# Three stages at the end of a two-block network on one Trainium2 core: the branches join the block of the projection behind them

## The chip, the core and the metric

The kernel runs on one core of one Trainium2 chip, as one program in one launch. The metric is the device time of one execution in microseconds (us); lower is better. Everything is float32 at the interface; matrix products run on TensorE, elementwise work on VectorE (DVE), ScalarE (ACT) and GpSimd (POOL), and SyncE (SP) issues most transfers.

## What is computed

Two network blocks in a row, on 1024 tokens of width 1024. The change touches only the end of the second block (with 16 meta tokens ahead, so 1040 tokens). Cut to that, the reference is:

```python
o_a = hgrn2_mixer(q, fl + b_f[l], iv, og, lb_all[l], head_norm_g[l])   # (1040, 512)
o_b = pool_mixer(pin, w_pool[l], pool_scale[l])                        # (1040, 512)
mix = jax.nn.sigmoid(ga) * (o_a @ w_branch_a[l]) + jax.nn.sigmoid(gb) * (o_b @ w_branch_b[l])
h = h + mix @ w_out[l]
z = rmsnorm(h, norm2_g[l])
u, v = jnp.split(z @ w_up[l], 2, axis=-1)
u = causal_dwconv(u, conv_w[l], conv_b[l])
h = h + (jax.nn.silu(u) * v) @ w_down[l]
```

Here `w_branch_a` and `w_branch_b` are 512x1024, `w_out` is 1024x1024, `w_up` is 1024x5632 and `w_down` 2816x1024.

## The kernel before

Every matrix product is made of three: each operand x is split into hi, its rounding to the type fp32r, and lo = x - hi, and TensorE adds hi*hi, lo*hi and hi*lo in PSUM. A weight therefore goes through four steps: SP issues the load into a buffer `raw`, ACT copies it to `w_hi`, POOL subtracts to give `w_lo`, TensorE multiplies.

The program is a row of blocks. In a block each engine works through its own list in order; at the end of a block the engines meet at a barrier. `clear_semaphores` clears all semaphores used so far and holds a second meeting. The blocks are: `first` (norm, projections, recurrence of the first network block), then a clearing; `middle` (first output projection, first feed-forward, mixer of the second block); then straight behind it `branches`, a block of its own; then a clearing; then `ending` (second output projection and second feed-forward). The stages of one block are run one behind the other on each engine by `run`.

**`branches` (L3320 to L3424).** It makes `mix`, transposed (features in partitions, 1040 tokens in columns), in 8 chunks n of 128 features. First the mixer's results `mixed_oa` and `mixed_ob` are split: ACT makes four hi pieces of oa and four of ob (L3393), DVE the lo pieces (L3409). For each chunk SP loads 128 columns of both branch weights into one half of `raw` (L3348) and the two gates' logits from DRAM (L3353), for two chunks ahead; ACT splits the weights (L3385) and takes the sigmoid of the gates (L3389); POOL makes `w_lo` (L3360). TensorE multiplies in two halves, 36 products of 348 or 344 columns for branch a into `out[0]` and 36 for branch b into `out[1]` (L3375). DVE multiplies each half with its gate straight from PSUM (L3417, L3418), adds the two (L3421); ACT makes `mix_hi` (L3402, the tile `blk_hi`) and DVE `mix_lo` (L3423, `blk_lo`). TensorE waits for `gated` before it writes a half again.

**`project_and_norm` with the tag `wout2` (L1725 to L1937).** TensorE multiplies `mix` with `w_out`. SP loads the 8 row blocks of `w_out` into three `raw` buffers (L1780), ACT makes `w_hi` (L1873), POOL `w_lo` (L1803). Token tiles 0 and 1 are computed together, block after block of the weight as it comes ready: 12 products of 512 columns for each block, 96 in all (L1816). Then each further tile takes 48 products by itself (the third of them is the meta tile with 16 rows). DVE adds the residual `tokens_x` (L1924), which SP has loaded from DRAM (L1781, L1787), ACT sums squares (L1858), DVE scales with `wout_gains` (L1930), TensorE transposes, and the split tiles go back to `blk_hi` and `blk_lo`. The feed-forward `ffn2` follows in the same block, and TensorE starts its first products before the last tile is turned.

Memory: the results `mixed_ob` and `mixed_oa` lie from byte 196064 of each partition on (`MIXED`), and `tokens_x` from 196576 (`TOKENS`) in the same place; the branches' buffers and those of `wout2` both begin at `STAGE`, so they overlap, which the barrier between the blocks makes safe. PSUM has eight banks: the branches use six of them, `wout2` all eight.

The loop that sets TensorE's order in the branches:

```python
for n in range(KD):
    pe.wait_ge(w_lo_ready, n + 1)
    for b, (hi, lo) in enumerate((oa, ob)):
        if n:
            pe.wait_ge(gated, 2 * (n - 1) + b + 1)
        ...
```

Of the kernel before, what the change touches and what calls it, by code (L numbers as in the profile page):

```python
# [187 lines left out]
Quarter0 = namedtuple("Quarter0", "load gpsimd tensor scalar vector")  # L188
FirstUp = namedtuple("FirstUp", "first_load second_load first_hi first_lo first_dense second_dense")
# [405 lines left out]
RAWS = 3  # L595
GN_EPS = 64e-5
# [1128 lines left out]
def project_and_norm(nc, tag, w, hi, lo, x, ident, gain, x_src, following, post_gain=None, x_dst=None,  # L1725
                     meta_src=None, sources=None):
# [6 lines left out]
    with Scope(nc, tag, at=STAGE1 if sources else STAGE) as s:  # L1733
        w_hi = s.sb("w_hi", [P, KD, D], F32R)
        w_lo = s.sb("w_lo", [P, KD, D], F32R)
        raw = s.sb("raw", [P, RAWS, D])
        sums, std, inv = (s.sb(n, [P, 2 * tiles]) for n in ("sums", "std", "inv"))
        eps = s.sb("eps", [P, 1])
        normed = s.sb("normed", [P, 2, D])
# [5 lines left out]
        out = [s.ps(f"out{e}", [P, 2, 512]) for e in range(2)]  # L1745
        turned = [s.ps(f"turned{e}", [P, KD, P]) for e in range(2)]
# [52 lines left out]

        def gpsimd(pool):  # L1800
            for n, k in enumerate(order):
                pool.wait_ge(w_hi_ready, n + 1)
                nc.gpsimd.tensor_tensor(w_lo[:, k, :], raw[:, n % RAWS, :], w_hi[:, k, :], ALU.subtract).then_inc(  # L1803
                    w_lo_ready, 1)
# [7 lines left out]
        def tensor(pe):  # L1812
            def product(i, k):
                for part, (a, b) in enumerate(((hi, w_hi), (lo, w_hi), (hi, w_lo))):
                    for h in range(2):
                        mm = nc.tensor.matmul(bank(i)[0:rows(i), h, :], a[:, k, columns(i)],  # L1816
                                              b[:, k, 512 * h:512 * h + 512],
# [14 lines left out]
            for n, k in enumerate(order):  # L1832
# [3 lines left out]
                last = [product(i, k) for i in range(2)]  # L1836
# [18 lines left out]
        def scalar(act):  # L1855
# [13 lines left out]
            for n, k in enumerate(order):  # L1869
                if sources:  # L1870
                    nc.scalar.activation(hi[:, k, :], sources[k], ACT.Copy).then_inc(src_hi_ready, 1)
                act.wait_ge(raw_landed[n % RAWS], 16 * (n // RAWS + 1))
                nc.scalar.activation(w_hi[:, k, :], raw[:, n % RAWS, :], ACT.Copy).then_inc(w_hi_ready, 1)  # L1873
# [15 lines left out]
        def vector(dve):  # L1889
# [12 lines left out]

            vec.memset(eps[:], RMS_EPS).then_inc(eps_ready, 1)
# [7 lines left out]
            for i in range(tiles):  # L1911
                if i == 2:
                    dve.wait_ge(x_landed, 32 if meta is not None else 16)
# [23 lines left out]
    return Stage(sync, gpsimd, tensor, scalar, vector)  # L1937
# [1382 lines left out]
def branches(nc, ins, proj, oa_full, ob_full, mix_hi, mix_lo):  # L3320

    w = [ins["w_branch_a_2"][0], ins["w_branch_b_2"][0]]
    with Scope(nc, "branch", at=STAGE) as s:
        raw = s.sb("raw", [P, 2, KD, P])
        w_hi, w_lo = (s.sb(n, [P, 2, KD, P], F32R) for n in ("w_hi", "w_lo"))
        gates = s.sb("gates", [P, 2, 2, T2])
        out = [s.ps(f"out{e}", [P, 3, 512]) for e in range(2)]
        w_landed = [s.sem(f"w_landed{e}") for e in range(2)]
        gates_landed = [s.sem(f"gates_landed{e}") for e in range(2)]
        gates_active = s.sem("gates_active")  # L3330
        o_hi_ready, o_lo_ready, w_hi_ready, w_lo_ready = (
            s.sem(n) for n in ("o_hi_ready", "o_lo_ready", "w_hi_ready", "w_lo_ready"))
        product_ready, gated, mixed, mix_hi_ready, mix_lo_ready = (
            s.sem(n) for n in ("product_ready", "gated", "mixed", "mix_hi_ready", "mix_lo_ready"))
        oa, ob = ([s.sb(f"{n}{part}", [P, 4, T2], F32R) for part in ("hi", "lo")] for n in ("oa", "ob"))
        split = [(o[0][:, k, :], o[1][:, k, :], full[:, k, :]) for o, full in ((oa, oa_full), (ob, ob_full))
                 for k in range(4)]
        block = s.block()
        pieces = [(c, m, bank) for bank, (c, m) in enumerate(THIRDS)]

        @block.sync
        def _(sp):
            for n in range(KD):
                e = n % 2
                if n >= 2:
                    sp.wait_ge(w_lo_ready, n - 1)
                for b in range(2):
                    sp.dma_start(raw[:, e, 4 * b:4 * b + 4, :], w[b][:, n * P:(n + 1) * P].rearrange(  # L3348
                        "(k p) m -> p k m", p=P)).then_inc(w_landed[e], 16)
                if n >= 2:  # L3350
                    sp.wait_ge(mix_lo_ready, n - 1)
                for b in range(2):
                    sp.dma_start(gates[:, e, b, :], proj[:, n + 8 * b, :]).then_inc(gates_landed[e], 16)  # L3353

        @block.gpsimd
        def _(pool):
            for n in range(KD):
                e = n % 2
                pool.wait_ge(w_hi_ready, n + 1)
                nc.gpsimd.tensor_tensor(w_lo[:, e], raw[:, e], w_hi[:, e], ALU.subtract).then_inc(w_lo_ready, 1)  # L3360

        @block.tensor
        def _(pe):
            for n in range(KD):
                e = n % 2
                pe.wait_ge(w_lo_ready, n + 1)
                for b, (hi, lo) in enumerate((oa, ob)):
                    if n:
                        pe.wait_ge(gated, 2 * (n - 1) + b + 1)
                    for k in range(4):  # L3370
                        if n == 0:
                            pe.wait_ge(o_lo_ready, 4 * b + k + 1)
                        for part, (x, y) in enumerate(((w_hi, hi), (w_hi, lo), (w_lo, hi))):
                            for c, m, bank in pieces:
                                mm = nc.tensor.matmul(out[b][:, bank, 0:m], x[:, e, 4 * b + k, :], y[:, k, c:c + m],  # L3375
                                                      start=k == 0 and part == 0, stop=k == 3 and part == 2)
                    mm.then_inc(product_ready, 1)

        @block.scalar
        def _(act):  # L3380
            def weight_hi(n):
                act.wait_ge(w_landed[n % 2], 32 * (n // 2 + 1))
                if n >= 2:
                    act.wait_ge(product_ready, 2 * (n - 1))
                nc.scalar.activation(w_hi[:, n % 2], raw[:, n % 2], ACT.Copy).then_inc(w_hi_ready, 1)  # L3385

            def gate(n):
                act.wait_ge(gates_landed[n % 2], 32 * (n // 2 + 1))
                nc.scalar.activation(gates[:, n % 2], gates[:, n % 2], ACT.Sigmoid).then_inc(gates_active, 1)  # L3389

            weight_hi(0)
            for hi, _, full in split:
                nc.scalar.activation(hi, full, ACT.Copy).then_inc(o_hi_ready, 1)  # L3393
            weight_hi(1)
            gate(0)
            for n in range(KD):
                if 1 <= n < KD - 1:
                    weight_hi(n + 1)
                if n + 1 < KD:
                    gate(n + 1)  # L3400
                act.wait_ge(mixed, n + 1)
                nc.scalar.activation(mix_hi[:, n, :], gates[:, n % 2, 0, :], ACT.Copy).then_inc(mix_hi_ready, 1)  # L3402

        @block.vector
        def _(dve):
            vec = nc.vector
            for n, (hi, lo, full) in enumerate(split):
                dve.wait_ge(o_hi_ready, n + 1)
                vec.tensor_tensor(lo, full, hi.bitcast(F32), ALU.subtract).then_inc(o_lo_ready, 1)  # L3409
            for n in range(KD):  # L3410
                e = n % 2
                dve.wait_ge(gates_active, n + 1)
                for b in range(2):
                    g = gates[:, e, b, :]
                    dve.wait_ge(product_ready, 2 * n + b + 1)
# [105 lines left out]
```

## Time and profile before

| | us |
|---|---|
| median of 3 runs | 3173.93 (3172.97 to 3174.86) |
| the profiled execution's own time | 3172.25 |
| its span in the trace | 3170.5 |
| TensorE busy | 3044.5, 96% of the span |
| branches, first product to last | 2197.8 to 2290.4 |
| first of the 96 products of tiles 0 and 1, and start of their last pair | 2303.9 and 2327.2 |

Time in the trace runs from the start of the span. An engine's busy time is that of its instructions; the bracket behind a row of the timeline is how long the engine was idle before it and what it waited for. "SPq" and "ACTq" rows are issues of transfers, not the transfers. PEclk is the clock granted to TensorE as a share of full speed, 2.4 GHz: 1.00 or 0.50 at any moment, and between them where a stretch holds both.

### The profile page before, as it was taken

To read this page: it belongs to the slowest core of one execution; us is meant where nothing else is said; L and a number is where in the kernel's file an instruction comes from. 1 tells how busy PE (TensorE), PEld (TensorE's weight loads), DVE (VectorE), ACT (ScalarE), POOL (GpSimd) and SP (SyncE) were. 2 spreads that over 40 slices of the span, in tenths; PEclk is the share of its full clock that TensorE was granted. 3 is DMA by queue.
4 is the path that set the end of the run, shared out by engine and by line. 5 is a ranking of instruction groups with operands and counts; after the bars stand their busy time and mean duration, and the time that the engine had idled before them with its cause. 6 is when DMAs were issued, how large, how long until landed. Compare 5 with 4: busy or idle time off the path is not lost. (4 is left out here: it accounts for less than half of the span.)

```text
span 3170.5 us, 52419 instructions
## 1 busy us (share of the span) xinstructions
PE 3044.5 (96%) x22212; PEld 2639.2 (83%) x22212; DVE 1519.7 (48%) x2121; ACT 1044.6 (33%) x1503; POOL 751.7 (24%) x634
## 2 busy tenths in 40 slices
PE   7999999799999999999999999998899999999999
PEld 6787888677888887888998989898868888888887
DVE  6898654543433334356365665663422333333333
ACT  3233443433112221143455656553322112111112
POOL 0003321312112221121243344341121222221121
PEclk9999999899999999999999999999999999999999
DMA  3110000412111111132111010112331111111111
GB/s 124 43 47 28 3 3 3 140 62 66 52 40 46 46 46 60 41 102 88 41 48 48 28 48 28 41 59 85 107 119 41 60 47 46 46 47 52 40 40 73
DMA packets 198465, 173.28 MB, mean 55 GB/s; under 512 B 8813, under 2 KB 180421, under 8 KB 198021
## 3 DMA queue, kind: packets, MB, share of 16 engines
q1 hardware_dynamic: 191365, 162.01, 16.1%
q10 hardware_dynamic: 6912, 8.52, 0.8%
q8 instruction: 147, 2.41, 0.3%
q14 instruction: 41, 0.34, 0.0%
HBM read 149.41 MB, written 21.10 MB: 54 GB/s over the span
## 5 line engine op out<-in xcount | busy, mean ns | idle before, releaser
L2092 POOL TENSOR_TENSOR ffn_w_lo<-ffn_raw,ffn_w_hi 128x1024 fp32r<-128x1024 f32 x86 | 207.1, 2408 | 1052.6 <-ACT ffn_w_hi L2252 794.4
L2113 PE MATMUL ffn_out<-blk_hi,ffn_w_hi 128*128 128x512 f32 (+1 forms) x1584 | 446.2, 369 | 3.7 <-DVE blk_lo L1900 2.5
L2113 PE MATMUL ffn_out<-blk_hi,ffn_w_lo 128*128 128x512 f32 (+1 forms) x1584 | 445.6, 369 | 0.0
L2113 PE MATMUL ffn_out<-blk_lo,ffn_w_hi 128*128 128x512 f32 (+1 forms) x1584 | 445.0, 369 | 0.0
L3146 PE MATMUL mix_e<-blk_hi,mix_w_hi 128*128 128x348 f32 (+1 forms) x1056 | 349.0, 330 | 5.6 <-DVE blk_lo L2371 2.9
L3146 PE MATMUL mix_e<-blk_lo,mix_w_hi 128*128 128x348 f32 (+1 forms) x1056 | 342.1, 324 | 0.0
L3146 PE MATMUL mix_e<-blk_hi,mix_w_lo 128*128 128x348 f32 (+1 forms) x1056 | 341.1, 323 | 0.0
L2113 PEld LDWEIGHTS ffn_out<-blk_hi,ffn_w_hi 128*128 128x128 f32 x1584 | 288.7, 189 | 49.3 <-issue 4.7
L2113 PEld LDWEIGHTS ffn_out<-blk_lo,ffn_w_hi 128*128 128x128 f32 x1584 | 288.8, 189 | 44.0
L2113 PEld LDWEIGHTS ffn_out<-blk_hi,ffn_w_lo 128*128 128x128 f32 x1584 | 288.3, 189 | 44.5
L2252 ACT ACTIVATE ffn_w_hi<-ffn_raw 128x1024 fp32r<-128x1024 f32 x44 | 46.7, 1061 | 740.3 <-PE ffn_out L2113 740.3
L2383 DVE SCALAR_TENSOR_TENSOR ffn_y<-ffn_out,top_table,ffn_y 128x1023 f32<-128x1023 f32 x88 | 112.8, 1281 | 368.5 <-ACT ffn_y L2268 364.4
L2420 DVE TENSOR_TENSOR tokens_x<-ffn_acc,tokens_x 128x512 f32<-128x512 f32 x288 | 194.5, 688 | 130.3 <-PE ffn_acc L2150 130.3
L2150 PE MATMUL ffn_acc<-ffn_d_hi,ffn_hid_hi 128*128 128x512 f32 x576 | 227.4, 395 | 13.7 <-DVE tokens_x L2420 12.4
L2150 PE MATMUL ffn_acc<-ffn_d_lo,ffn_hid_hi 128*128 128x512 f32 x576 | 224.6, 390 | 0.0
L2150 PE MATMUL ffn_acc<-ffn_d_hi,ffn_hid_lo 128*128 128x512 f32 x576 | 224.3, 389 | 0.0
L3146 PEld LDWEIGHTS mix_e<-blk_hi,mix_w_hi 128*128 128x128 f32 x1056 | 201.1, 190 | 10.2 <-issue 3.9
L3146 PEld LDWEIGHTS mix_e<-blk_lo,mix_w_hi 128*128 128x128 f32 x1056 | 201.0, 190 | 0.3
L3146 PEld LDWEIGHTS mix_e<-blk_hi,mix_w_lo 128*128 128x128 f32 x1056 | 200.9, 190 | 0.0
L2697 POOL TENSOR_TENSOR mix_w_lo<-mix_raw,mix_w_hi 128x1024 fp32r<-128x1024 f32 x44 | 107.3, 2438 | 287.0 <-ACT mix_w_hi L2747 286.8
L2380 DVE SCALAR_TENSOR_TENSOR ffn_y<-ffn_out,top_table,ffn_y 128x1026 f32<-128x1026 f32 x44 | 56.6, 1287 | 222.9 <-ACT ffn_y L2268 220.4
L589 DVE SCALAR_TENSOR_TENSOR mixed_conv<-in_c,top_table,mixed_conv 128x1024 f32<-128x1024 f32 x120 | 155.9, 1299 | 3.8
(385 smaller groups left out, 5415.7 us busy)
## 6 DMA issues: line engine op xcount, KB each, us to landing
ffn_raw<-ffn_up SPq DMA_DIRECT2D x44, 512.0 KB, 3.8
mix_raw<-w_in SPq DMA_DIRECT2D x44, 512.0 KB, 3.8
ffn_raw<-w_up SPq DMA_DIRECT2D x44, 512.0 KB, 3.8
ffn_d_raw<-ffn_down SPq DMA_DIRECT2D x11, 1024.0 KB, 5.6
ffn_d_raw<-w_down SPq DMA_DIRECT2D x11, 1024.0 KB, 5.8
proj_w_raw<-w_in_first SPq DMA_DIRECT2D x19, 512.0 KB, 3.8
branch_gates<-proj SPq DMA_DIRECT2D x16, 520.0 KB, 4.7
wout_raw<-w_out SPq DMA_DIRECT2D x16, 512.0 KB, 3.9
```

The source lines that it names most:

```text
L589: nc.vector.scalar_tensor_tensor(conv[:, f, :], c[:, f, t:t + T], table[:, column:column + 1], conv[:, f, :], ALU.mult, ALU.add).then_inc( ...
L2092: G.by(nc.gpsimd.tensor_tensor(w_lo[i % 2][:], raw[i % 2][:], w_hi[i % 2][:], ALU.subtract), f"lo{i}")
L2113: mm = nc.tensor.matmul(o, a[i % 2][:, k, :], b[:, k, first:first + n], start=k == 0 and part == 0, stop=k == KD - 1 and part == 2)
L2150: mm = nc.tensor.matmul(acc[:, t % 3, :], a[:, 1 - par, k, i * P:(i + 1) * P], b[:, k, 512 * h:512 * h + 512], start=k == 0 and part == 0, ...
L2252: A.by(nc.scalar.activation(w_hi[i % 2][:], raw[i % 2][:], ACT.Copy), f"hi{i}")
L2380: V.by(vec.scalar_tensor_tensor(y3, out[0][:, :, 2 - back:2 - back + SPAN], column(at, i), y3, ALU.mult, ALU.add), name)
L2383: V.by(vec.scalar_tensor_tensor(y[:, i % 2, back:T], flat[i % 2][:, 0:T - back], column(at, i), y[:, i % 2, back:T], ALU.mult, ALU.add), name)
L2420: V.by(vec.tensor_tensor(dst, acc[:, t % 3, :], dst, ALU.add), f"down{t}")
L2697: tt(w_lo[n % 2][:], raw[:], w_hi[n % 2][:], ALU.subtract).then_inc(lo_ready, 1)
L3146: last = nc.tensor.matmul(dst[:, 0:m], a[n % 2][:, kd, :], b[:, kd, c:c + m], start=kd == 0 and part_ == 0, stop=kd == KD - 1 and part_ == 2)
```

## The change

1. `branches` is no block of its own any more. It gives back a stage, which is run in the block `ending` ahead of `wout2` and `ffn2`. So on each engine the work of `wout2` follows that of the branches without a barrier. The clearing of semaphores that stood between them now stands ahead of the branches.
2. The buffers are placed by hand, so that the weights of `w_out` go to room that the branches don't use or have done with. `WOUT2_HI` and `WOUT2_LO` give the place of each of the 8 pieces, and `WOUT2_AFTER` the number of branch products (of 16) that must be done before a piece may be written: none for pieces 0 and 1, 14 for piece 2, 15 for pieces 3 to 6, 16 for piece 7.
3. ACT makes the first four `w_hi` (`first_hi`) in its last turn of the branches, ahead of the wait for the last `mixed`; TensorE takes products of `wout2` as soon as the weight piece and the piece of `mix` are there. PSUM is laid out so that tile 0 of `wout2` has banks that the branches leave free; tile 1 waits for the gating of the next to last half.
4. The gates now lie in the place of `mixed_ob`. So the branches take ob first and oa second, and SP issues the first gates only when the four lo pieces of ob are made (`o_lo_ready` 4); the weights of the second chunk are issued behind them.
5. `tokens_x` shares its place with the gates, so its first tiles are loaded when the branches' last `mix_lo` is done, and its last three (where `raw` lies) when the last `w_lo` is made.

```diff
+FIRST_WOUT2 = 4
+WOUT2_HI = [103168, 137472, 112640, 145152, 153344, 161536, 169728, 86528]
+WOUT2_LO = [133376, 108544, 178432, 149248, 157440, 165632, 173824, 90624]
+WOUT2_AFTER = [0, 0, 14, 15, 15, 15, 15, 16]
+WOUT2_RAW = TOKENS + 5 * D * 4
...
@@ project_and_norm
-        out = [s.ps(f"out{e}", [P, 2, 512]) for e in range(2)]
-        turned = [s.ps(f"turned{e}", [P, KD, P]) for e in range(2)]
+        out = [s.ps("out0", [P, 2, 512])]
+        if mixed:
+            turned = [s.ps(f"turned{e}", [P, KD, P]) for e in range(2)]
+        out.append(s.ps("out1", [P, 2, 512]))
...
+        def split_weight(act, n):
+            if mixed and WOUT2_AFTER[n]:
+                act.wait_ge(mixed.product_ready, WOUT2_AFTER[n])
+            act.wait_ge(raw_landed[n % RAWS], 16 * (n // RAWS + 1))
+            nc.scalar.activation(w_hi[order[n]], raw[:, n % RAWS, :], ACT.Copy).then_inc(w_hi_ready, 1)
+
+        def first_hi(act):
+            for n in range(FIRST_WOUT2):
+                split_weight(act, n)
+
         def sync(sp):
+            if mixed:
+                sp.wait_ge(mixed.o_lo_ready, KD)
             for n, k in enumerate(order):
                 if n >= RAWS:
                     sp.wait_ge(w_lo_ready, n - RAWS + 1)
                 sp.dma_start(raw[:, n % RAWS, :], w[k * P:(k + 1) * P, :]).then_inc(raw_landed[n % RAWS], 16)
+            if mixed:
+                sp.wait_ge(mixed.product_ready, 2 * KD)
+                sp.wait_ge(mixed.mix_lo_ready, KD)
             sp.dma_start(x[:, 0:2, :], x_src[:, 0:2, :]).then_inc(first_x_landed, 16)
...
-            sp.dma_start(x[:, 2:NT, :], x_src[:, 2:NT, :]).then_inc(x_landed, 16)
-            if meta is not None:
+            if mixed:
+                sp.dma_start(x[:, 2:5, :], x_src[:, 2:5, :]).then_inc(x_landed, 16)
                 sp.dma_start(meta[:], meta_src).then_inc(x_landed, 16)
+                sp.wait_ge(w_lo_ready, KD)
+                sp.dma_start(x[:, 5:NT, :], x_src[:, 5:NT, :]).then_inc(x_landed, 16)
+            else:
+                sp.dma_start(x[:, 2:NT, :], x_src[:, 2:NT, :]).then_inc(x_landed, 16)
...
         def gpsimd(pool):
             for n, k in enumerate(order):
+                if mixed and n == 1:
+                    pool.wait_ge(mixed.w_lo_ready, KD - 1)
+                elif mixed and WOUT2_AFTER[n]:
+                    pool.wait_ge(mixed.product_ready, WOUT2_AFTER[n])
                 pool.wait_ge(w_hi_ready, n + 1)
...
-                last = [product(i, k) for i in range(2)]
+                if mixed:
+                    pe.wait_ge(mixed.mix_lo_ready, k + 1)
+                last = [product(0, k)]
+                if mixed and n == 0:
+                    pe.wait_ge(mixed.gated, 2 * KD - 1)
+                last.append(product(1, k))
...
@@ branches: buffers by hand, functions in place of a block
+    gates = at(MIXED, "gates", [P, 2, 2, T2])
+    oa = [at(86528, "oahi", [P, 4, T2], F32R), at(116736, "oalo", [P, 4, T2], F32R)]
+    ob = [at(145152, "obhi", [P, 4, T2], F32R), at(161792, "oblo", [P, 4, T2], F32R)]
...
-        split = [(o[0][:, k, :], o[1][:, k, :], full[:, k, :]) for o, full in ((oa, oa_full), (ob, ob_full))
+    split = [(o[0][:, k, :], o[1][:, k, :], full[:, k, :]) for o, full in ((ob, ob_full), (oa, oa_full))
...
             if n >= 2:
                 sp.wait_ge(mix_lo_ready, n - 1)
+            elif n == 0:
+                sp.wait_ge(o_lo_ready, 4)
             for b in range(2):
                 sp.dma_start(gates[:, e, b, :], proj[:, n + 8 * b, :]).then_inc(gates_landed[e], 16)
...
-                for b, (hi, lo) in enumerate((oa, ob)):
+            for i, (b, hi, lo) in enumerate(((1, *ob), (0, *oa))):
...
             if n + 1 < KD:
                 gate(n + 1)
+            else:
+                following.first_hi(act)
             act.wait_ge(mixed, n + 1)
...
@@ ending
+    with Scope(nc, "branch") as b:
+        branch, mixed = branches(nc, ins, branch_buffers(nc), scratch["proj2"], oa, ob, hi, lo, b)
...
-    run(nc, "ending", wout, ffn)
+        run(nc, "ending", branch(first_wout), wout, ffn)
```

How the instructions stand now, at three places. First ACT at the seam, where the branches' last chunk ends and the splits of `w_out` begin. Before:

```order
L3402 ACTIVATE blk_hi<-branch_gates 128x1040
L3385 ACTIVATE branch_w_hi<-branch_raw 128x1024
L3389 ACTIVATE branch_gates<-branch_gates 128x2080
L3402 ACTIVATE blk_hi<-branch_gates 128x1040 x2
L155 UNCONDITIONAL_BRANCH
L212 UNCONDITIONAL_BRANCH
L1873 ACTIVATE wout_w_hi<-wout_raw 128x1024 x8
```

and now (the numbers tell buffers apart, 20892 being piece 0 of `w_hi`):

```order
L3462 ACTIVATE blk_hi<-branch_gates 128x1040
L1801 ACTIVATE wout_w_hi_20892<-wout_raw 128x1024
L1801 ACTIVATE wout_w_hi_20893<-wout_raw 128x1024
L1801 ACTIVATE wout_w_hi_20894<-wout_raw 128x1024
L1801 ACTIVATE wout_w_hi_20895<-wout_raw 128x1024
L3462 ACTIVATE blk_hi<-branch_gates 128x1040
L1801 ACTIVATE wout_w_hi_20896<-wout_raw 128x1024
```

Four of the eight splits stand ahead of the last `mix_hi` (L3462), and the block's end is gone.

TensorE at the same seam, before:

```order
L3375 MATMUL branch_out<-branch_obhi,branch_w_lo 128x348 x2
L3375 MATMUL branch_out<-branch_obhi,branch_w_lo 128x344
L155 UNCONDITIONAL_BRANCH
L207 UNCONDITIONAL_BRANCH
L1816 MATMUL wout_out<-wout_w_hi,blk_hi 128x512 x2
```

and now:

```order
L3434 MATMUL branch_out<-branch_oahi,branch_w_lo_20866 128x348 x2
L3434 MATMUL branch_out<-branch_oahi,branch_w_lo_20866 128x344
L1859 MATMUL wout_out<-wout_w_hi_20892,blk_hi 128x512 x2
L1859 MATMUL wout_out<-wout_w_hi_20892,blk_lo 128x512 x2
L1859 MATMUL wout_out<-wout_w_lo_20900,blk_hi 128x512 x2
```

The number and the order of the products are the same; only the block's end between them is gone, and the last half is oa's.

ACT at the branches' beginning, before:

```order
L3385 ACTIVATE branch_w_hi<-branch_raw 128x1024
L3393 ACTIVATE branch_oahi<-mixed_oa 128x1040 x4
L3393 ACTIVATE branch_obhi<-mixed_ob 128x1040 x4
L3385 ACTIVATE branch_w_hi<-branch_raw 128x1024
L3389 ACT_TABLE_LOAD
L3389 ACTIVATE branch_gates<-branch_gates 128x2080 x2
```

and now:

```order
L3443 ACTIVATE branch_w_hi_20863<-branch_raw_20861 128x1024
L3451 ACTIVATE branch_obhi<-mixed_ob 128x1040 x4
L3451 ACTIVATE branch_oahi<-mixed_oa 128x1040 x4
L3443 ACTIVATE branch_w_hi_20864<-branch_raw_20862 128x1024
L3447 ACT_TABLE_LOAD
L3447 ACTIVATE branch_gates<-branch_gates 128x2080 x2
```

ob and oa have changed places; the second `branch_w_hi` (the weights of chunk 1) still stands ahead of the first gates.

## Rows read from the trace of the kernel before

**Rows 1.** The page: span, and its first part (busy time, share, instructions).

```profile
span 3170.5 us, 52419 instructions
...
PE 3044.5 (96%) x22212; PEld 2639.2 (83%) x22212; DVE 1519.7 (48%) x2121; ACT 1044.6 (33%) x1503; POOL 751.7 (24%) x634
```

**Rows 2.** Timeline of TensorE at the seam: start, us, instruction, count, idle before.

```profile
2289.73 0.64 PE L3375 MATMUL branch_out<-branch_obhi,branch_w_lo 128*128 128x348 f32 x3
2303.93 1.22 PE L1816 MATMUL wout_out<-wout_w_hi,blk_hi 128*128 128x512 f32 x2 [13.56 <-POOL wout_w_lo L1803]
...
2307.20 0.63 PE L1816 MATMUL wout_out<-wout_w_hi,blk_lo 128*128 128x512 f32 x2
...
2327.18 0.63 PE L1816 MATMUL wout_out<-wout_w_lo,blk_hi 128*128 128x512 f32 x2
```

**Rows 3.** Timelines of DVE, SP and ACT at the seam.

```profile
2294.12 1.24 DVE L3423 TENSOR_TENSOR blk_lo<-branch_gates,blk_hi 128x1040 fp32r<-128x1040 f32 x1 [1.14 <-ACT blk_hi L3402]
...
2296.86 17.31 SPq L1780 DMA_DIRECT2D wout_raw<-w_out  x8
...
2281.66 1.08 ACT L3402 ACTIVATE blk_hi<-branch_gates 128x1040 fp32r<-128x1040 f32 x1 [1.94 <-DVE branch_gates L3421]
...
2300.39 1.06 ACT L1873 ACTIVATE wout_w_hi<-wout_raw 128x1024 fp32r<-128x1024 f32 x1 [6.30 <-DMA wout_raw<-w_out]
```

**Rows 4.** Tile wout_raw: time to landing; line L1803: ns min/median/max, first and last start.

```profile
DMA to landing us min/median/max: 3.5/3.9/5.5
...
L1803 POOL TENSOR_TENSOR wout_w_lo<-wout_raw,wout_w_hi x16: 2352/2406/3400, 585.1 to 2319.0; 128x1024 fp32r<-128x1024 f32 x16
```

**Rows 5.** Transfers issued from 2296 to 2330: KB each, us to landing.

```profile
wout_gains<-norm_g SPq DMA_DIRECT2D x1, 512.0 KB, 7.3
```

**Rows 6.** Timelines of DVE and SP where the block middle ends and branches begins.

```profile
2188.79 0.43 DVE L3058 TENSOR_TENSOR mixed_oa<-mix_o,mixed_oa 128x260 f32<-128x260 f32 x1
...
2189.49 0.37 SPq L3348 DMA_DIRECT2D branch_raw<-w_branch_a  x1
```

**Rows 7.** Timelines of DVE, TensorE and SP: splits of oa, chunk 0, transfers in chunk 1.

```profile
2195.12 5.99 DVE L3409 TENSOR_TENSOR branch_oalo<-mixed_oa,branch_oahi 128x1040 fp32r<-128x1040 f32 x4 [5.90 <-ACT branch_oahi L3393]
...
2197.80 1.21 PE L3375 MATMUL branch_out<-branch_oahi,branch_w_hi 128*128 128x348 f32 x3 [10.79 <-DVE branch_oalo L3409]
...
2215.88 0.81 SPq L3353 DMA_DIRECT2D branch_gates<-proj  x2
...
2217.22 0.51 SPq L3348 DMA_DIRECT2D branch_raw<-w_branch_b  x1
```

**Rows 8.** Transfers by line, those issued about 2192 and those about 2217.22: us to landing.

```profile
branch_raw<-w_branch_b SPq DMA_DIRECT2D x1, 256.0 KB, 7.5
...
branch_raw<-w_branch_b SPq DMA_DIRECT2D x1, 256.0 KB, 5.3
```

**Rows 9.** Timelines of ACT, DVE and TensorE about the end of chunk 0.

```profile
2201.72 1.06 ACT L3385 ACTIVATE branch_w_hi<-branch_raw 128x1024 fp32r<-128x1024 f32 x1
...
2204.10 3.78 ACT L3389 ACTIVATE branch_gates<-branch_gates 128x2080 f32<-128x2080 f32 x2
...
2207.86 0.87 DVE L3417 TENSOR_TENSOR branch_gates<-branch_out,branch_gates 128x696 f32<-128x696 f32 x1
2208.65 0.50 DVE L3418 TENSOR_TENSOR branch_gates<-branch_out,branch_gates 128x344 f32<-128x344 f32 x1
...
2210.69 0.64 PE L3375 MATMUL branch_out<-branch_oahi,branch_w_hi 128*128 128x348 f32 x3
```

**Rows 10.** Windows (PE, PEld, DVE, ACT, POOL busy; clock; DMA), and TensorE's timeline at 1446.57.

```profile
2293.00:2293.50 0.50, 0.00 (x0) 0.00 (x0) 0.00 (x0) 0.48 (x1) 0.00 (x0) 0.67 0.00 0
...
1447.00:1448.00 1.00, 1.00 (x5) 1.00 (x5) 0.96 (x2) 0.80 (x1) 0.00 (x0) 0.50 0.87 212
...
1446.57 0.60 PE L3146 MATMUL mix_e<-blk_hi,mix_w_hi 128*128 128x348 f32 x1 [2.94 <-DVE blk_lo L2371]
```

**Rows 11.** Tile branch_oalo: ns min/median/max of its DVE splits.

```profile
L3409 DVE TENSOR_TENSOR branch_oalo<-mixed_oa,branch_oahi x4: 1230/1230/2533, 2195.1 to 2199.9; 128x1040 fp32r<-128x1040 f32 x4
```

More of the change, by code:

```diff
@@ L188 @@
 Quarter0 = namedtuple("Quarter0", "load gpsimd tensor scalar vector")
+Branch = namedtuple("Branch", "raw w_hi w_lo gates oa ob")
+Mixed = namedtuple("Mixed", "o_lo_ready w_lo_ready product_ready gated mix_lo_ready")
+FirstWout = namedtuple("FirstWout", "first_hi")
 FirstUp = namedtuple("FirstUp", "first_load second_load first_hi first_lo first_dense second_dense")
@@ L1871, in scalar @@
                     nc.scalar.activation(hi[:, k, :], sources[k], ACT.Copy).then_inc(src_hi_ready, 1)
-                act.wait_ge(raw_landed[n % RAWS], 16 * (n // RAWS + 1))
-                nc.scalar.activation(w_hi[:, k, :], raw[:, n % RAWS, :], ACT.Copy).then_inc(w_hi_ready, 1)
+                if not mixed or n >= FIRST_WOUT2:
+                    split_weight(act, n)
             act.wait_ge(eps_ready, 1)
@@ L1912, in vector @@
                 if i == 2:
-                    dve.wait_ge(x_landed, 32 if meta is not None else 16)
+                    dve.wait_ge(x_landed, 48 if mixed else 16)
                 m = rows(i)
@@ L3317, in mixer2 @@
     return Stage(sync, gpsimd, tensor, scalar, vector), First(first_load, first_hi, first_dense, second_dense)
-def branches(nc, ins, proj, oa_full, ob_full, mix_hi, mix_lo):
-    w = [ins["w_branch_a_2"][0], ins["w_branch_b_2"][0]]
[L3323 to L3335, printed above, removed]
-        split = [(o[0][:, k, :], o[1][:, k, :], full[:, k, :]) for o, full in ((oa, oa_full), (ob, ob_full))
[L3337 to L3366, printed above, removed]
-                for b, (hi, lo) in enumerate((oa, ob)):
[L3368 to L3415, printed above, removed]
-                    g2 = g[:, 0:2 * THIRD].rearrange("p (a b) -> p a b", a=2)
-                    vec.tensor_tensor(g2, out[b][:, 0:2, 0:THIRD], g2, ALU.mult)
-                    vec.tensor_tensor(g[:, 2 * THIRD:], out[b][:, 2, 0:T2 - 2 * THIRD], g[:, 2 * THIRD:],
-                                      ALU.mult).then_inc(gated, 1)
-                dve.wait_ge(gated, 2 * n + 2)
-                vec.tensor_tensor(gates[:, e, 0, :], gates[:, e, 0, :], gates[:, e, 1, :], ALU.add).then_inc(mixed, 1)
-                dve.wait_ge(mix_hi_ready, n + 1)
-                vec.tensor_tensor(mix_lo[:, n, :], gates[:, e, 0, :], mix_hi[:, n, :].bitcast(F32),
-                                  ALU.subtract).then_inc(mix_lo_ready, 1)
@@ new lines, in branch_buffers, with at @@
+def branch_buffers(nc):
+    def at(offset, name, shape, dt=F32):
+        return Scope(nc, "branch", at=offset).sb(name, shape, dt)
+    raw = [at(a, f"raw{e}", [P, KD, P]) for e, a in enumerate((108544, 182528))]
+    w_hi = [at(a, f"w_hi{e}", [P, KD, P], F32R) for e, a in enumerate((112640, 186624))]
+    w_lo = [at(a, f"w_lo{e}", [P, KD, P], F32R) for e, a in enumerate((178432, 190720))]
+    gates = at(MIXED, "gates", [P, 2, 2, T2])
+    oa = [at(86528, "oahi", [P, 4, T2], F32R), at(116736, "oalo", [P, 4, T2], F32R)]
+    ob = [at(145152, "obhi", [P, 4, T2], F32R), at(161792, "oblo", [P, 4, T2], F32R)]
+    return Branch(raw, w_hi, w_lo, gates, oa, ob)
@@ L3443, in program @@
             mixed = [t[:, f, :] for t in (rkv, conv) for f in range(4)]
-            middle(nc, ins, consts, table, ident, x, x_src, mixed, first, second, scratch)
+            oa, ob = middle(nc, ins, consts, table, ident, x, x_src, mixed, first, second, scratch)
         clear_semaphores(nc)
-        ending(nc, ins, table, ident, x, second, scratch, out)
+        ending(nc, ins, table, ident, x, oa, ob, second, scratch, out)
 def first_mixer(nc, ins, consts, table, ident, x_src, r):
```

132 lines of the change are left out of this document (116 added, 16 removed).

## The prediction

> **What bounds the kernel now.** I read the page first: TensorE is busy for 96% of the span [rows 1]. A change that moves no product can win only where TensorE stands still or runs at its lower clock. So next come the places where it waits, in the order of their length; the longest single one is the seam that this change works on.
>
> There [rows 2] the last triple of branch products starts at 2289.73 and ends at 2290.37; the first product of the second output projection starts at 2303.93, after 13.56 us of nothing. Then the clock is down: the four pairs up to 2307.20 take 3.27 us. From there 43 pairs start in 2327.18 - 2307.20 = 19.98 us, 0.465 us a pair, so four pairs are worth 1.86 us. The low clock costs 3.27 - 1.86 = 1.41 us.
>
> What fills the 13.56 us is a chain [rows 3]: gating, adding and splitting the last chunk until 2294.12 + 1.24 = 2295.36; the block's end and the clearing until SP issues the first load at 2296.86; its landing, for which ACT sits idle until 2300.39; its split on ACT (1.06) and on POOL (about 2.4, [rows 4]).
>
> **The seam after the change.** I count from X, the end of the last branch product (2290.37 in the old trace; all steps below are in the old trace's time).
>
> TensorE needs for each weight piece 12 products, six pairs, 6 x 0.465 = 2.79 us. Piece k must be ready at X + 2.79 k: 2290.4, 2293.2, 2295.9, 2298.7, 2301.5, 2304.3, 2307.1, 2309.9. Are they?
>
> - A chunk lasts (2290.37 - 2210.69) / 7 = 11.4 us [rows 2, 9]. The last gates are issued when `mix_lo` of chunk 5 is done, 2295.4 - 2 x 11.4 = 2272.6, and the loads of pieces 0 to 2 right behind them, some 17 us before X: no matter.
> - ACT is free after the last but one `mix_hi`, at 2281.66 + 1.08 = 2282.7 [rows 3]. `w_hi` 0, 1, 2 are done at 2283.8, 2284.9, 2286.0; the 14 branch products that piece 2 asks for are there a chunk before X, at 2279.0.
> - POOL at 2.4 us each: `w_lo` 0, 1, 2 at 2286.2, 2288.6, 2291.0.
> - The load of piece 3 is issued at 2286.2 and lands 3.9 us later [rows 4], at 2290.1; `w_hi` 2291.2, `w_lo` 2293.6. This stands on ACT ahead of the last `mix_hi`, which could start at 2293.0 at the earliest. So nobody waits.
> - The last adding on DVE wants to start at 2291.8, while POOL works on piece 3. If it must wait until 2293.6, it ends at 2294.9, `mix_hi` at 2296.0, `mix_lo` at 2297.3; `mix_lo` is needed only by piece 7.
> - Piece 4 goes through ACT behind that `mix_hi`: 2297.1, `w_lo` at 2299.7 (needed 2301.5: 1.8 us to spare, the least of all). Pieces 5, 6 and 7, at 2.4 us each: 2302.1, 2304.5, 2306.9 (2.2 to 3.0 us to spare).
>
> So TensorE goes on without a gap and without losing its clock. **Worth: 13.56 + 1.41 = 15.0 us.**
>
> What moves past SP's and DVE's queues here: the first `tokens_x` are issued when `mix_lo` is done and the load of piece 7 has been issued, at about 2299.7, the gains right behind. The gains took 7.3 us to land [rows 5], so 2307.5; tile 0 is done at about X + 20.9 = 2311.3. The last three tiles follow when `w_lo` 7 is made, 2307, and DVE asks for them one tile (48 products of 0.2325 us, 11.2 us) after tile 1, at about 2324. I cost these at nothing; cover 4 us; without it each us late is a us lost.
>
> **The clearing** is not removed, it moves ahead of the branches. From `middle` to `branches` it took 2189.49 - (2188.79 + 0.43) = 0.27 us from DVE's last instruction to SP's first issue [rows 6]; over the seam with the clearing 2296.86 - 2295.36 = 1.50 us [rows 3]. **Cost: 1.2 us**, in full on the path, as everything in the branches hangs on the first load. From both sides: nothing to 1.5.
>
> **The beginning of the branches.** Here the change adds a wait. SP may issue the first gates only when four lo pieces of ob are made, and behind that wait are queued the weights of chunk 1. In the old trace four such splits ended at 2195.12 + 5.99 = 2201.11 [rows 7]; with the clearing 2202.3. In a chunk in the middle the second half of the weights is issued 2217.22 - 2215.88 = 1.34 us behind the first gates [rows 7]: now 2203.7. It landed 5.3 us after its issue with only gates ahead and nothing behind, and 7.5 us in the crowd at the beginning, with gates behind it too [rows 8]: 2209.0 or 2211.2. I take 2209.7, nearer the first, because only the first gates are ahead now.
>
> Then it goes in ACT's order, which I read off the old trace [rows 9]: from the start of this split to the end of the first sigmoid 2204.10 + 1.9 - 2201.72 = 4.3 us (it holds the table load); the gates themselves have landed by then, being issued earlier. Two gatings on DVE, 2208.65 + 0.50 - 2207.86 = 1.3 us, free `out[0]`; with some 0.25 us of handing over, TensorE may begin chunk 1 at 2209.7 + 5.9 = 2215.6. It is done with chunk 0 at 2210.69 [rows 9] + 1.2 = 2211.9. **Cost: a new wait of 3.7 us**, between 2.9 (landing 2209.0) and 5.2 (2211.2). Before there was none, as ACT had both sigmoids done before the product. POOL's `w_lo` of chunk 1, 2.4 us behind its `w_hi` of 2210.8, is done by 2213.5 and doesn't decide.
>
> **Its clock.** Three us after TensorE stopped at 2290.37 the half microsecond from 2293.0 shows a clock of 0.67 [rows 10], on its way from 1.00 to 0.50; and behind a pause of only 2.94 us, at 1446.57, the next full microsecond stands at 0.50 [rows 10]. So I expect chunk 1 to begin at the lower clock and to lose what four pairs lost, 1.4 us, or up to half of 3.3 us, 1.65. **Cost 1.5 us**; nothing if the wait stays under some 2.9.
>
> From chunk 2 on, the loads are issued in the old order and DVE waits for TensorE, so the lateness is carried and not repeated; swapping ob and oa moves no work.
>
> **The sum:** -15.0 + 1.2 + 3.7 + 1.5 = -8.6 us. The profiled execution took 3172.25 us, so it would take 3163.7; the median of the runs is 1.7 us higher, 3173.9, and I forecast 3165.3 for the median. With the bounds: -15.0 + 1.5 + 5.2 + 1.65 = -6.6 at worst and -15.0 + 0 + 2.9 + 0 = -12.1 at best.
>
> **The rivals.**
>
> A. *The beginning costs little* (12%): the weights of chunk 1 land sooner, since nothing is under way when the gates are issued, the wait is 2.5 us and the clock holds. For: one 512 KB load of `w_out` by itself lands in 3.9 us [rows 4]. Against: 1 MB of gates lies ahead, and the 5.3 us were measured with just that. -15.0 + 1.2 + 2.5 = -11.3, so 3162.6.
>
> B. *POOL and DVE get in each other's way at the seam* (15%). POOL now works there without a pause. One of the four splits of oa took 2533 ns against 1230 for the others [rows 11], the first, which began while POOL was splitting. Each such meeting can cost up to one POOL instruction, 2.4 us. One is in my schedule and leaves 1.8 us; a second ahead of piece 4 would make it 0.6 late, with the pieces behind it as late, and two more would reach 3 us, the clock being held since each stop is short. -8.6 + 3 = -5.6 at the most, -8.0 with one: about 3167. The Trainium skill, page "SBUF — State Buffer", section "Who interferes with whom", says that a DVE instruction with two SBUF inputs and a GpSimd instruction that reads SBUF exclude each other for their whole length, whichever was issued first. By that rule, the trace agrees.
>
> C. *The seam keeps its gap* (4%), the slower side. ACT has `w_hi` 3 ahead of the last `mix_hi`, and `w_hi` 3 hangs on a load that hangs on POOL's `w_lo` 0. If one of these is held up, everything behind it stops, and TensorE waits for the weights as before while the clearing and the beginning still cost their 6.4 us. Price: the gap of 15.0 comes back: -8.6 + 15.0 = +6.4, 3180.3. It decides from a gap of 8.6 us on. Against it: the loads are issued 17 us ahead.
>
> D. *The change doesn't do what it says* (3%): TensorE goes on into the projection, but the last three tiles of `tokens_x` or the feed-forward's first weights, now issued behind the last `w_lo`, come late and give the gain back behind tile 2. Half the gain: about 3170.
>
> **How the numbers follow.** My forecast has 66%, A 12%, B 15%, C 4%, D 3%. About 0.2%, 6.3 us, is what a measurement of this kernel can tell from no change, so the bound for faster is 3167.6. The forecast's own range, 3161.8 to 3167.3, lies under it, and so does A: 78%; of B a small part, 3%: faster 0.81. Within: the rest of B, D, and what the forecast's costs could run over: 0.16. Slower: C, 0.03. The range that leaves out 2 in 10 is 3161.5 to 3169.0.
>
> **What would show it.** In the trace after: no TensorE gap over 0.3 us between the last branch product and the second output projection, and clock 1.00 through it; the first gates' issue some 12 us behind the first weights' and not 1; a new wait of 3 to 5 us ahead of chunk 1, with the sigmoid late, and clock 0.50 behind it; branches starting 1.2 us later. Wrong would be: a wait at the seam for `w_lo` 4 to 7 (B, C), no wait ahead of chunk 1 (A), or waits behind tile 2 that weren't there (D).

## The result and the profile after

The changed kernel takes 3161.82 us, the median of 6 runs (3157.54 to 3165.90); beside it the kernel before took 3173.45 us (3170.56 to 3175.96). The ratio is 0.9962 with a 95% interval from 0.9950 to 0.9975, so 8 to 16 us less. Over all 21 executions of the changed kernel in this study the mean is 3162.1 us, over 57 of the kernel before 3173.2 us: 11.1 us less, give or take 1.4.

TensorE is busy for 96% of the span, as before [rows 1]. The page's first part:

```profile
span 3164.1 us, 52431 instructions
...
PE 3047.7 (96%) x22212; PEld 2641.7 (83%) x22212; DVE 1520.2 (48%) x2121; ACT 1043.8 (33%) x1503; POOL 750.4 (24%) x634
```

The seam, which answers to [rows 2]; the timeline of TensorE:

```profile
2298.49 0.64 PE L3434 MATMUL branch_out<-branch_oahi,branch_w_lo 128*128 128x348 f32 x3
2298.97 0.63 PE L1859 MATMUL wout_out<-wout_w_hi,blk_hi 128*128 128x512 f32 x2
...
2320.82 0.62 PE L1859 MATMUL wout_out<-wout_w_lo,blk_hi 128*128 128x512 f32 x2
2321.46 0.64 PE L1859 MATMUL wout_out<-wout_w_hi,blk_hi 128*16 128x512 f32 x2
```

There is no bracket on the row at 2298.97: TensorE had no idle time. Pair follows pair from there on in about 0.465 us; the 96 products need 22.5 us, where before the idle time and the products together took from 2290.2 to 2327.9. The rows of ACT, DVE, POOL and SP that answer to [rows 3]:

```profile
2291.40 2.95 ACT L1801 ACTIVATE wout_w_hi<-wout_raw 128x1024 fp32r<-128x1024 f32 x3
2298.65 1.06 ACT L1801 ACTIVATE wout_w_hi<-wout_raw 128x1024 fp32r<-128x1024 f32 x1 [4.30 <-DMA wout_raw<-w_out]
2303.39 1.08 ACT L3462 ACTIVATE blk_hi<-branch_gates 128x1040 fp32r<-128x1040 f32 x1 [3.67 <-DVE branch_gates L3480]
...
2300.51 2.85 DVE L3480 TENSOR_TENSOR branch_gates<-branch_gates 128x1040 f32<-128x1040 f32 x1
2304.49 1.24 DVE L3482 TENSOR_TENSOR blk_lo<-branch_gates,blk_hi 128x1040 fp32r<-128x1040 f32 x1 [1.14 <-ACT blk_hi L3462]
...
2292.53 9.73 POOL L1847 TENSOR_TENSOR wout_w_lo<-wout_raw,wout_w_hi 128x1024 fp32r<-128x1024 f32 x4 [8.85 <-ACT wout_w_hi L1801]
2305.55 7.16 POOL L1847 TENSOR_TENSOR wout_w_lo<-wout_raw,wout_w_hi 128x1024 fp32r<-128x1024 f32 x3 [3.30 <-ACT wout_w_hi L1801]
...
2308.46 0.37 SPq L1817 DMA_DIRECT2D tokens_x<-x  x1
```

X, the end of the branches, is taken here as 2298.97, the start of the product behind them. Four `w_lo` are ready at X + 3.3; the addition on DVE (2300.51) lasts 2.85 us and not 1.24, while POOL is at work; the weights run ahead of TensorE all the same.

The beginning of the branches, answering to [rows 6, 7 and 9]:

```profile
2190.20 0.43 DVE L3108 TENSOR_TENSOR mixed_oa<-mix_o,mixed_oa 128x260 f32<-128x260 f32 x1
...
2192.03 0.37 SPq L3407 DMA_DIRECT2D branch_raw<-w_branch_a  x1
...
2203.63 1.49 SPq L3414 DMA_DIRECT2D branch_gates<-proj  x2
...
2205.64 0.51 SPq L3407 DMA_DIRECT2D branch_raw<-w_branch_b  x1
...
2212.03 1.06 ACT L3443 ACTIVATE branch_w_hi<-branch_raw 128x1024 fp32r<-128x1024 f32 x1 [7.72 <-DMA branch_raw<-w_branch_b]
...
2217.83 0.71 PE L3434 MATMUL branch_out<-branch_obhi,branch_w_hi 128*128 128x348 f32 x3 [3.49 <-DVE branch_gates L3477]
```

The chain is to be read downwards: the gates are issued 11.6 us behind the first weights, the second weights behind the gates; ACT is idle for 7.72 us until they have landed; TensorE stands 3.49 us for the gating of chunk 0. Behind it the clock fell in this execution. In the windows, the figure behind the length and the five engines' busy times is the clock:

```profile
2218.00:2219.00 1.00, 1.00 (x7) 1.00 (x7) 0.96 (x3) 0.17 (x1) 0.00 (x0) 1.00 0.00 0
2219.00:2220.00 1.00, 1.00 (x7) 1.00 (x6) 1.00 (x1) 0.00 (x0) 0.00 (x0) 0.65 0.00 0
2220.00:2221.00 1.00, 1.00 (x5) 1.00 (x4) 0.17 (x1) 0.80 (x1) 0.00 (x0) 0.50 0.00 0
2221.00:2222.00 1.00, 1.00 (x5) 1.00 (x5) 0.69 (x1) 1.00 (x2) 0.00 (x0) 0.50 0.00 0
```

**A measure without the noise of the rest.** The block `middle` ends at 2189.22 in the profile before and at 2190.63 here, though no line ahead of it was changed; over all profiles of this study it ended between 2184.5 and 2193.1. The stretch from the first product of the meta tile to the end of the span, in contrast, is 842.5 to 842.7 us long in every profile. So I compare the *local length*, from DVE's last instruction in `middle` to the end of the span: 3170.5 - 2189.22 = 981.3 before, 3164.1 - 2190.63 = 973.5 after. Locally this execution won 7.8 us.

### The profile page after: what moved, and what is told of

The parts are those of the page before. It is cut to its first block and busy times, and to the rows that moved or that the text cites. A ratio compares the mean times of both kernels' runs of the same rounds, so it can differ in the third digit from the quotient of the medians.

```text
span 3164.1 us, 52431 instructions
## 1 busy us (share of the span) xinstructions
PE 3047.7 (96%) x22212; PEld 2641.7 (83%) x22212; DVE 1520.2 (48%) x2121; ACT 1043.8 (33%) x1503; POOL 750.4 (24%) x634
## 5 line engine op out<-in xcount | busy, mean ns | idle before, releaser
L3196 PEld LDWEIGHTS mix_e<-blk_hi,mix_w_hi 128*128 128x128 f32 x1056 | 200.9, 190 | 10.2 <-issue 3.9
```

The lines of the kernel that those rows point to most:

```text
L3196: last = nc.tensor.matmul(dst[:, 0:m], a[n % 2][:, kd, :], b[:, kd, c:c + m], start=kd == 0 and part_ == 0, stop=kd == KD - 1 and part_ == 2)
```

## The experiments

**Again, as it is** (`a0_again`, `a1_third`, `a2_fourth`). No edit. The first stood beside the first three experiments below:

> The changed kernel as it is, timed again in five rounds. The timed gain so far (11.6 us by the medians, ratio 0.9962, 0.9950 to 0.9975) is larger than what the one profiled execution shows from the start of the branches on (about 7.8 us). Theory, spread: the profiled execution is one draw out of many, and the stages outside the change vary by some us from run to run; a second profile shows the same local parts (seam -15.1, clearing +1.1, wait ahead of chunk 1 +3 to +4, low clock behind it +1.5), and the ratio lies between 0.9960 and 0.9978. Rival, cheap beginning: in most executions the wait ahead of chunk 1 is short and the clock holds, so a second profile shows a wait under 2.5 us and no 0.50 behind it, and the ratio is near 0.9960.

Ratio 0.9959 (0.9946 to 0.9973); wait 4.01 us, clock down behind it, local length 973.8. The expected local parts were there. The second:

> The changed kernel a third time, beside e6, e4 and e5. The two profiles so far show from the end of the block middle to the end of the span 973.5 and 973.8 us, 7.8 and 7.4 less than the kernel before, of which the stretch behind tile 1 is 842.6 in all; the times that aren't profiled have given about 13 us less. Theory, spread: a third profile shows the same local length within 0.5 us and the difference is in what comes ahead of the branches, which no line of the change touches. Rival, cheap beginning: a profile that happens to be fast shows a wait of under 2.5 us ahead of chunk 1 and a local length of 970 or less. If it comes out at 973 to 974 with a total near 3159, the spread ahead of the branches is the answer.

Ratio 0.9966 (0.9952 to 0.9979); the wait is 3.30 us, but the clock holds, as the same window shows:

```profile
2220.00:2221.00 1.00, 1.00 (x9) 1.00 (x8) 0.00 (x0) 1.00 (x2) 0.00 (x0) 1.00 0.00 0
```

Local length 971.6, so the 0.5 us that I expected as spread was too little: whether the clock falls differs between executions of the same kernel.

> The changed kernel, fourth time, beside the next three. Open: 16 timed executions average 11.2 us less than the kernel before, while three profiles give a local gain of 7.4, 7.8 and 9.7 us (from the end of the block middle on). Behind a wait of 3.3 to 3.5 us ahead of chunk 1 the clock fell in three profiles and held in three others (1.6 us). Theory, real mixture: the wait is there in every execution, the clock is a toss, so the mean gain is about 8.6 +- 1, and over all five-round sets the mean comes down towards 9 to 10. Rival: executions without a profile have a shorter wait, and the mean stays above 11.

Ratio 0.9965 (0.9951 to 0.9978); wait 3.40 us, clock held, local length 971.9. The local gain over the four profiles is 7.8, 7.4, 9.7 and 9.4, on average 8.6 us. The mean of the times stayed at 11.1 (9.7 to 12.5), which is outside "9 to 10" and where the rival had put it; its interval reaches down to the theory. No profile showed a wait under 3.3 us.

**The clearing alone** (`e2_clear_added`), on the kernel before:

```diff
         run(nc, "middle", wout, ffn, mixer)
+    clear_semaphores(nc)
     branches(nc, ins, proj, oa, ob, hi, lo)
```

> The kernel before, with one more clearing of semaphores between the blocks middle and branches (the one behind the branches stays). Theory: SP's first issue moves from 0.27 to about 1.4 us behind DVE's last instruction, everything behind is later by as much: 1.1 us slower, ratio 1.0004. Rival: the clearing's cost is hidden by the engines that come late anyway: 0. The trace tells them apart, the times hardly.

Ratio 1.0002 (0.9993 to 1.0011), which tells nothing. In the trace the first branch product comes 9.65 us behind the end of `middle`, before it was 8.58: the clearing costs 1.07 us there, in full. It costs as much again behind it: TensorE begins chunk 0 at the lower clock, and now stays there for longer. A triple of products takes 1.07 us at the lower clock and some 0.64 at the full one. Before, the first at full clock:

```profile
2201.23 0.63 PE L3375 MATMUL branch_out<-branch_oalo,branch_w_hi 128*128 128x348 f32 x3
```

That is 3.43 us behind the first product. With the clearing it is 5.85 us:

```profile
2200.61 1.21 PE L3375 MATMUL branch_out<-branch_oahi,branch_w_hi 128*128 128x348 f32 x3 [11.86 <-DVE branch_oalo L3409]
...
2206.46 0.64 PE L3375 MATMUL branch_out<-branch_oalo,branch_w_hi 128*128 128x348 f32 x3
```

From the first branch product to the last triple it is 92.9 us and not 91.9. The local length is 983.4, 2.2 us more than before.

**The wait alone** (`e3_wait_added`), on the kernel before:

```diff
                 if n >= 2:
                     sp.wait_ge(mix_lo_ready, n - 1)
+                elif n == 0:
+                    sp.wait_ge(o_lo_ready, 4)
```

> The kernel before, with SP's wait for four lo pieces ahead of the first gates (and so ahead of the weights of chunk 1), without need. Theory: it reproduces the beginning of the changed kernel: a wait of 3.5 us (2.9 to 5.2) ahead of chunk 1 with the clock at 0.50 behind it for some 3 us, 5.0 us slower in all, ratio 1.0016. Rival, no cost: the wait stays under 1 us because the crowd of the first loads is thinner: under 1 us slower.

Ratio 1.0017 (1.0007 to 1.0026), local length 986.6, 5.3 us more; of these, 4.6 lie in the branches and 0.8 at the seam, which this edit doesn't touch. TensorE stands ahead of chunk 1 in a kernel that has nothing else of the change:

```profile
2217.57 0.71 PE L3377 MATMUL branch_out<-branch_oahi,branch_w_hi 128*128 128x348 f32 x3 [2.88 <-DVE branch_gates L3420]
...
2219.00:2220.00 1.00, 1.00 (x5) 1.00 (x4) 0.91 (x1) 0.06 (x1) 0.00 (x0) 0.50 0.00 0
```

The wait is shorter than the 3.5 us expected, at the lower edge of 2.9 to 5.2; the clock fell.

**The weights ahead of the wait** (`e1_weights_first`, and `e1_again`), on the changed kernel:

```diff
+        def weights(n):
+            for b in range(2):
+                sp.dma_start(raw[n % 2][:, 4 * b:4 * b + 4, :], w[b][:, n * P:(n + 1) * P].rearrange(
+                    "(k p) m -> p k m", p=P)).then_inc(w_landed[n % 2], 16)
+
+        weights(0)
+        weights(1)
         for n in range(KD):
             e = n % 2
             if n >= 2:
                 sp.wait_ge(w_lo_ready, n - 1)
-            for b in range(2):
-                sp.dma_start(raw[e][:, 4 * b:4 * b + 4, :], w[b][:, n * P:(n + 1) * P].rearrange(
-                    "(k p) m -> p k m", p=P)).then_inc(w_landed[e], 16)
+                weights(n)
```

> The changed kernel, but SP issues the weights of chunk 1 ahead of the wait for the four lo pieces of ob, so only the gates are behind that wait. Theory, queued weights: the wait of 3.5 us ahead of chunk 1 comes from the weights behind the wait and the gates; without it ACT splits them right behind the o splits, the table is loaded early, the first sigmoid ends at about the gates' landing + 2 us, some 7.5 us behind the gates' issue, and TensorE waits at most 0.5 us and keeps its clock: 5.0 us faster than the changed kernel, ratio to the kernel before about 0.9947 if the changed one is at 0.9962. Rival, gates late: the gates themselves are what is late, and the wait shrinks by 1 us at most: then 1 us faster.

> The weights of chunk 1 ahead of the wait, once more, on the same chip as the changed kernel. Theory: 4 us faster than the changed kernel on average (wait 3.5, clock 0.8 on average), local length 968 to 969, no wait ahead of chunk 1. Rival: under 2 us faster, the wait not being there in executions without a profile.

Ratios 0.9957 (0.9943 to 0.9970) and 0.9949 (0.9936 to 0.9963); local length 968.3 both times, 4.4 less than the changed kernel's average of 972.7. Chunk 1 follows without a bracket:

```profile
2211.80 0.64 PE L3439 MATMUL branch_out<-branch_oahi,branch_w_lo 128*128 128x348 f32 x3
2212.27 0.64 PE L3439 MATMUL branch_out<-branch_obhi,branch_w_hi 128*128 128x348 f32 x3
...
2206.55 1.95 ACT L3452 ACTIVATE branch_gates<-branch_gates 128x2080 f32<-128x2080 f32 x1 [1.94 <-DMA branch_gates<-proj]
```

So it was the weights queued behind the gates, not the gates. By the times of ten executions it is 3.8 us faster than the changed kernel (3158.3 against 3162.1), give or take 1.8.

**The weights later still** (`e7_weights_last`): as the changed kernel, but the weights of chunk 1 are issued behind the gates of chunk 1 too.

```diff
+            if n != 1:
+                weights(n)
             if n >= 2:
                 sp.wait_ge(mix_lo_ready, n - 1)
...
             for b in range(2):
                 sp.dma_start(gates[:, e, b, :], proj[:, n + 8 * b, :]).then_inc(gates_landed[e], 16)
+            if n == 1:
+                weights(n)
```

> The changed kernel, with the weights of chunk 1 issued behind the gates of chunk 1 too, so another 1 MB ahead of them. Theory: the weights land 2.5 to 3 us later, TensorE waits 6 to 6.5 us ahead of chunk 1 and the clock falls each time: 2.8 + 0.8 = 3.6 us slower than the changed kernel on average, timed as well as local. Rival (a shorter wait in executions without a profile): part of the delay is taken by slack there, and the timed difference is under 2 us while the local one is 3.6. Rival 2: the transfers share the engines anyway and nothing moves.

Ratio 0.9971 (0.9959 to 0.9982). The wait doubled:

```profile
2222.25 1.21 PE L3440 MATMUL branch_out<-branch_obhi,branch_w_hi 128*128 128x348 f32 x3 [6.81 <-DVE branch_gates L3483]
```

Local length 977.7, 4.9 more than the changed kernel's average; timed 3.4 more, give or take 2.7. Whether executions without a profile have a shorter wait stays undecided by this.

**No early splits** (`e4_first0`) and **half of them** (`e5_first2`), on the changed kernel:

```diff
-FIRST_WOUT2 = 4
+FIRST_WOUT2 = 0
```

(2 in place of 0 in the second.)

> The changed kernel with FIRST_WOUT2 = 0: ACT makes no w_hi of the projection ahead of the last mix_hi, so the barrier is gone but the early splits are too. Theory, early splits: the gain at the seam is that POOL has three w_lo ready when the branches end. Without them ACT starts w_hi 0 when mix_hi is done, 3.8 us behind the last branch product, w_lo 0 is ready at +7.3, and TensorE stands for 7.4 us, with the clock down behind it, 1.4: 8.8 us slower than the changed kernel, so about 1 us slower to 3 us faster than the kernel before. Rival, barrier: the barrier with the clearing was what cost, and this version loses 2 us at most.

> The changed kernel with FIRST_WOUT2 = 2: w_hi 2 and 3 come behind the last mix_hi. Theory, schedule by POOL: mix_hi starts at +2.7 behind the last branch product X, w_hi 2 is done at X + 4.9, w_lo 2 at X + 7.3, and TensorE asks for it at X + 5.6: a stop of 1.7 us, and as POOL needs 2.4 us a piece and TensorE 2.8, no further one: 1.7 us slower than the changed kernel, clock held. Rival, slack: w_lo 2 comes in time and nothing changes; rival, collisions of POOL and DVE: pieces 3 and 4 are late too, 4 us slower.

Ratios 0.9998 (0.9989 to 1.0008) and 0.9973 (0.9963 to 0.9983), local lengths 980.8 and 974.0. TensorE's timeline at the seam, without early splits and with half of them:

```profile
2304.58 1.22 PE L1859 MATMUL wout_out<-wout_w_hi,blk_hi 128*128 128x512 f32 x2 [7.26 <-POOL wout_w_lo L1847]
```

```profile
2304.99 0.73 PE L1859 MATMUL wout_out<-wout_w_hi,blk_hi 128*128 128x512 f32 x2 [1.71 <-POOL wout_w_lo L1847]
```

The stops were expected at 7.4 and 1.7 us. Without the early splits the seam, from the start of the last branch triple to the meta tile, is 32.0 us and before it was 38.1; the beginning of the branches takes 5.7 of these 6.2 us back, and the times show no difference from the kernel before. The early splits are worth 9 us of the 15 (by the local length, against the two profiles of the changed kernel in which the clock held as here; by the times 10.2, give or take 1.9). Two of the four bring all but a stop of 1.7 us (2.2 by the local length; by the times 3.3, give or take 1.8).

**Splits ahead of the first weights** (`e6_splits_first`, and `e6_again`), on `e1_weights_first`:

```diff
-        weight_hi(0)
-        for hi, _, full in split:
+        for n, (hi, _, full) in enumerate(split):
+            if n == 3:
+                weight_hi(0)
             nc.scalar.activation(hi, full, ACT.Copy).then_inc(o_hi_ready, 1)
```

> The changed kernel with the weights of chunk 1 issued ahead of the wait, and with ACT making three hi pieces of ob ahead of the first weight split. Before, ACT stood idle until the first weights landed, 5 us behind the end of the block middle, and POOL held up DVE's first lo piece, 2.5 us instead of 1.2, right ahead of the first product. Theory: now lo pieces 0 to 2 are done by then, the first product waits for the first w_lo alone and starts 8.6 us behind the end of middle and not 9.8: 1.2 us less than e1's local length of 968.3, 967.1, 14 us less than the kernel before. Rival: DVE's lo pieces now hold up POOL's first w_lo in turn, and nothing is won: 968.3.

> The version with both edits once more: local length 966 to 967 and about 15 us less than the kernel before, ratio 0.9952 (0.9940 to 0.9960).

Ratios 0.9949 (0.9935 to 0.9963) and 0.9948 (0.9935 to 0.9962); local length 966.0 and 966.1, 6.6 less than the changed kernel and 2.3 less than `e1_weights_first`. DVE's first three pieces now stand ahead of POOL's `w_lo`:

```profile
2194.31 3.54 DVE L3474 TENSOR_TENSOR branch_oblo<-mixed_ob,branch_obhi 128x1040 fp32r<-128x1040 f32 x3 [2.54 <-ACT branch_obhi L3457]
```

Half of the 2.3 us is what was expected: the first product comes 8.45 and 8.62 us behind `middle`, and in `e1_weights_first` and `e1_again` it was 9.76 and 9.73. The other half is the clock in chunk 0, which rises 3.4 us behind the first product again, and not 5.9. The mean of ten is 3157.4 us, 4.7 (give or take 2.1) less than the changed kernel and 15.7 less than the one before. The times alone can't tell it from `e1_weights_first`.

## Why the prediction was right or wrong

- **The seam, 15.0 us: shown.** No gap, clock 1.00. Relative to the end of `middle` the meta tile starts 7.8 us earlier, though the branches end 7.35 us later (2298.97 - 2190.63 against 2290.21 - 2189.22): 15.15 us. `w_lo` 7 was forecast for X + 16.5 and is done at 2312.98 + 2.38, X + 16.4. `e4_first0` and `e5_first2` put a gap back of the size that the same schedule gives.
- **Rival B: its mechanism is there, its price is not.** DVE's addition was held up once, as in the schedule. The Trainium skill, page "SBUF — State Buffer", section "Who interferes with whom", has a DVE instruction with two SBUF inputs contend with a GpSimd instruction that reads SBUF. By that rule, the trace agrees: 2.85 us against 1.24, ending 1.1 us behind POOL's fourth piece. No second meeting came before piece 4, and TensorE did not stop.
- **The clearing, 1.2 us: 1.07** in `e2_clear_added`, up to the first product.
- **The wait, 3.7 us: 3.49** (3.30 to 4.01 over four profiles). The landing was forecast at 2209.7 in old time; ACT began at 2212.03, which is 2210.6 with the 1.4 us of this execution taken off. It was 0.9 us late: SP needed 2.0 us and not 1.34 from the gates to the second weights, and these landed after 6.4 us and not 6.0. Chunk 0 ended 1.0 us later too (see the missing term), so the wait grew no longer.
- **Its clock, "Cost 1.5 us": the step that failed.** I took it as sure behind anything over 2.9 us. Behind waits of 2.9 to 4.0 us it fell in three profiles (2.88, 3.49 and 4.01) and held in four (3.30, 3.32, 3.40 and 3.49; the last in `e5_first2`). Of the four profiles of the changed kernel it cost 1.6 us in two and nothing in two, so 0.8 on average.
- **A term that was put at nothing: the lower clock in chunk 0.** I had carried its old length over. In all profiles chunk 0 begins at the lower clock. Where the first product came 8.5 to 8.6 us behind `middle` (before, `e3_wait_added` and both profiles of the version with the splits first) the full clock was back 3.3 to 3.5 us later. Where it came 9.6 to 10.0 us behind (the ten others) it was back 5.1 to 5.9 us later. In the changed kernel this cost 0.8 to 1.1 us; in `e2_clear_added` it appears with the clearing as the only edit, and in `e6_splits_first`, where the clearing stays and the first product comes earlier, it is gone.
- **The sum, -8.6 us.** The four profiles average -8.6 locally, but that the two agree is luck: the clock behind the wait was put 0.7 us too high, the clock in chunk 0 was left out, 1.0 us. The times say -11.6 in the first set and -11.1 +- 1.4 over all. The forecast of 3165.3 us was 3.5 us too slow, at the far side of what I called its own range, and as the two mis-sized terms cancel they don't account for it. A small part of it is that the profile before is one draw: the seam, from the last branch triple to the meta tile, was 38.1 us there and 38.2 and 39.0 in `e2_clear_added` and `e3_wait_added`, 0.3 more on average over the three. The rest, some 2 us, is open. The four profiled executions of the changed kernel took 3164.7 us on average, the other seventeen 3161.5, so it lies in executions that no trace shows; with four values against seventeen it can be chance too. A shorter wait there was neither shown nor ruled out: `e7_weights_last` and `e1_again` moved the times about as far as the local lengths.
- **Rivals.** A (the beginning costs little) had its short wait, 2.5 us, in no profile; its other half, that the clock holds, came true in two of four. C and D fell as well: loads were in time, and the stretch behind the meta tile is as long as before to 0.1 us.

## What to carry to other kernels

When two stages are joined, ask of each engine's queue what stands behind every new wait: here a wait that only the gates needed held up 512 KB of weights, and moving two issues ahead of it was worth 4.4 us locally. Taking the barrier away won 6.2 us at the seam, which the new beginning took back almost whole; the net gain came from the work that the slowest link of the next stage (here POOL, 2.4 us a piece) could do before the first was over. And 1.1 us that TensorE starts later behind a long idle time can cost 2: here the lower clock lasted longer as well. Where effects of a few us are at stake, find the stretch of the trace that the edit touches and compare its length, as stages that no one changed move the total by several us.

## What the runs showed that was not expected

Whether TensorE's clock falls behind a stop of 3 to 4 us is not fixed by the length of the stop: it fell behind 2.88 us, and behind 3.49 us it fell in one profile and held in another. In the profile after it fell only when products were running again: the window of 2218 is still at 1.00, that of 2219 at 0.65, that of 2220 at 0.50. The idle time ahead of the branches and the lower clock behind it go together: after 10.7 to 10.8 us of idle time the lower clock lasted 3.3 to 3.5 us (four profiles), after 11.8 to 12.2 us it lasted 5.1 to 5.9 us (ten profiles). What sets the one or the other, these runs don't show. And the stages ahead of the branches, the same instructions in each kernel, took between 2184.5 and 2193.1 us.
